# A decoder block with a mixture of experts on eight cores: the expert part without barriers around it, and with GpSimd's issues, the transposes and the final sums in another order

## The chip, the cores and the metric

The kernel runs on the 8 cores of one Trainium2 chip. Each core computes one sequence of the batch, with the same program and the same weights, and the cores exchange nothing. The time of a run is that of its slowest core, in microseconds. The profile is one profiled execution, read on its slowest core, core 5.

Two things make the cores differ: they share the chip's memory, and the tokens of each sequence choose their own experts, so the order of fetches in the expert part is data.

## The reference, cut to what matters

```python
h = modulate(rms_norm(x, norm1_g), shift1, scale1)          # x [2048, 2048] per core
proj = h @ w_in                                             # [2048, 5120]
y_a = gmlp_chunk_mixer(gelu(proj[:, :2048]), ...)           # chunks of 128, causal
y_b = short_conv_mixer(proj[:, 2048:], ...)                 # 3 taps
x = x + gate1 * (concat(y_a, y_b) @ w_out)
h = modulate(rms_norm(x, norm2_g), shift2, scale2)
# router: best of 4 groups, in it the best 2 of 8 experts; gates = p_group * softmax(2 values)
for each token and each of its 2 experts e:                 # 4096 pairs, 32 experts
    g, u = split(h_token @ w_gate_up[e])                    # [2048] @ [2048, 1024]
    y += gate * ((silu(g) * u) @ w_down[e])                 # [512] @ [512, 2048]
x = x + gate2 * y
out = modulate(rms_norm(x, norm_f_g), shift_f, scale_f)     # shift, scale: c_act @ w_ada_final
```

All shifts, scales and gates are silu(c) times w_ada or w_ada_final plus a bias.

## The kernel before, in words

The program has three parts, with a barrier (`phase(1)` and `phase(2)`, L227) behind the first and the second. At a barrier each of the five engines drains and then waits until all five have done so.

**The mixing part** (`sp_mix`, `pool_mix`, `act_mix`, `dve_mix`, `pe_mix`) makes the modulation vectors, normalizes and transposes x, multiplies by w_in, mixes, multiplies by w_out (groups ("o", t, og), 16 tiles of 128 tokens), and makes the second norm h2, which goes to DRAM (`h2_scr`, h_scr in the rows), as x1 does (`x1_scr`, x_scr in the rows). The router then picks two experts for each token (`dve_choose`). A pair's place in its expert's list is counted on TensorE (`pe_rank`, `dve_place`). GpSimd scatters the records (token, pair, gate) into `list_scr` with 32 indirect DMAs (L386), and `dve_units` works out, in tables of 47 x 47 and 47 x 32 numbers in every partition, which expert and which 256 rows of its list each of the 47 units takes. SyncE fetches expert 0's six pieces of weights into the stage buffers (L435).

**The expert part** (`sp_moe`, `pool_moe`, `act_moe`, `dve_moe`, `pe_moe`) runs 47 units, of up to 256 pairs each. A unit's weights are six pieces of 2 MB in float32: 0 to 3 are gate and up, 4 and 5 are down. GpSimd fetches them with indirect DMAs (L972, `pool_weights`) into six stage buffers, one for each piece. Where a unit has the same expert as the one before it, or nothing to do, its indices lie out of bounds and nothing is fetched: the stage buffer still holds the weights. Units with a fetch (31 of them besides expert 0) and units without one are spread over the 47. ScalarE casts one half of each piece to bf16 (L1018), VectorE the other (L1048), both two pieces ahead of use, into a ring of four. A stage buffer can be fetched into once its cast is done; a place of the ring once TensorE has used it.

TensorE does for unit u the four gate/up pieces (`pe_gate_up`, L1113, 32 matmuls for each piece), then transposes both blocks of tokens of unit u + 1 (`pe_turn`, L1098, 2 x 16, into the one PSUM tile psT), then the down product (`pe_down`, L1129, 8 groups of 4 into two PSUM tiles). ScalarE and VectorE copy psT out (L1024, L1054), ScalarE does silu (L1041), VectorE the product (L1076) and the scaling of the result (L1089). All engines work in order: VectorE and ScalarE take the cast of piece g + 2 ahead of the work on piece g.

GpSimd's queue in iteration u was: pieces 0, 1, 2 of unit u + 1; the gather of the tokens of unit u + 2 (L963); the scatter of the results of unit u - 1 (L980); pieces 3, 4, 5 of unit u + 1; the records of unit u + 4 (L954).

**The end part** adds the two results of each token on TensorE (L1219), adds x1, normalizes and modulates on VectorE (L1191, L1206, L1208), 16 tiles of 128 tokens. Tile t's result is written to DRAM from its place `ft` (L1173), and the place is then loaded with x1 of tile t + 4 (L1165): there are four places (`NEND`) for `ft` and four for `yy`.

## Time and profile before

| what | value |
| --- | --- |
| median of 3 runs (lowest, highest) | 2930.38 us (2922.7, 3045.78) |
| profiled execution, its time and its span | 2931.94 us, 2930.3 us (core 5) |
| spans of the eight cores | 2835.3 to 2930.3 us |
| granted TensorE clock of the cores | 0.915 to 0.925 |
| busy: PE, DVE, ACT, POOL | 75%, 48%, 31%, 24% |
| mixing part, to the last product with w_out and the counting | 0 to about 1208 us |
| last product with w_out done, first of the last eight scatters of records | 1187.3 and 1211.05 us |
| first and last gate/up matmul of the expert part | 1277.4 and 2720.5 us |
| last scatter of results, first load of the end part | 2731.2 and 2739.1 us |
| last write of the output issued | 2926.15 us |

How to read it. PE is TensorE's matmuls, PEld its weight loads, DVE VectorE, ACT ScalarE, POOL GpSimd, SP SyncE. A name with q behind it (SPq, POOLq) is the engine's sequencer. The share of busy time is a mean over three parts that have different limits, so each part has to be read in its own stretch. A row of a chain or of a timeline begins with its start and its duration in us; what stands in square brackets is the engine's idle time before it and what ended that. PEclk is the granted share of TensorE's clock, DMA share the mean busy share of the core's 16 DMA engines.

### The profile page before, as it was taken

To read this page: it belongs to the slowest core of one execution; us is meant where nothing else is said; L and a number is where in the kernel's file an instruction comes from. 1 tells how busy PE (TensorE), PEld (TensorE's weight loads), DVE (VectorE), ACT (ScalarE), POOL (GpSimd) and SP (SyncE) were. 2 spreads that over 40 slices of the span, in tenths; PEclk is the share of its full clock that TensorE was granted. 3 is DMA by queue.
4 is the path that set the end of the run, shared out by engine and by line. 5 is a ranking of instruction groups with operands and counts; after the bars stand their busy time and mean duration, and the time that the engine had idled before them with its cause. 6 is when DMAs were issued, how large, how long until landed. Compare 5 with 4: busy or idle time off the path is not lost.

```text
span 2930.3 us, 42945 instructions; the slowest of 8 cores (2835.3 to 2930.3 us)
## 1 busy us (share of the span) xinstructions
PE 2203.7 (75%) x15576; PEld 1388.2 (47%) x15576; DVE 1408.6 (48%) x2126; ACT 918.9 (31%) x922; POOL 710.4 (24%) x726
## 2 busy tenths in 40 slices
PE   0359999899995999258878787888777876878422
PEld 0346664444442544145556555565555554556200
DVE  0354544223332777634544555555445444545466
ACT  0352211000000222134444544444444443545111
POOL 0000000000000011244434444444443443443000
PEclk9999999999997999579999999999999999999755
DMA  9996776655648555768989688499898989987576
GB/s 178 207 197 98 114 116 100 106 98 93 116 73 208 173 148 147 217 192 290 352 276 352 223 265 260 147 325 335 275 350 291 344 292 317 356 289 289 193 280 243
DMA packets 108283, 654.01 MB, mean 223 GB/s; under 512 B 45248, under 2 KB 46000, under 8 KB 61616
## 3 DMA queue, kind: packets, MB, share of 16 engines
q0 software_dynamic: 89856, 537.43, 63.2%
q1 hardware_dynamic: 18224, 113.85, 12.4%
q8 instruction: 131, 2.15, 0.3%
q14 instruction: 72, 0.59, 0.1%
HBM read 921.75 MB, written 92.39 MB: 346 GB/s over the span
## 4 chain that ended last, share of the span: by engine, by line
PE 53%; DMA 27%; issue 7%; DVE 7%; SPq 2%; ACT 2%; another core or an unknown queue 2%; POOL 1%; POOLq 0%; DVEq 0%; ACTq 0%
PE ps L810 21%; PE ps L1113 15%; DMA thru<-w_down,widx 14%; PE ps L1129 6%; PE ps L868 4%; PE ps L821 3%; DMA big<-x 3%; PE psT L1098 2%; DVE ysb L1089 2%; DMA out<-ft 2%; SPq L411 2%; DMA thru<-w_ada 1%; DMA thru<-w_out 1%; DMA thru<-w_ada_final 1%
## 5 line engine op out<-in xcount | busy, mean ns | idle before, releaser
L1113 PE MATMUL ps<-hgT,ring 128*128 128x256 bf16 x4512 | 525.9, 276 | 34.7 <-issue 28.4
L1113 PEld LDWEIGHTS ps<-hgT,ring 128*128 128x128 bf16 x4512 | 443.8, 99 | 115.4 <-issue 51.1
L810 PE MATMUL ps<-turn,thru 128*128 128x512 bf16 x2048 | 453.2, 381 | 0.0
L1129 PE MATMUL ps<-ring,actT 128*128 128x512 bf16 x1136 | 302.1, 413 | 83.7 <-DVE ysb L1089 80.6
L972 POOL DMA_INDIRECT big<-w_gate_up,widx x188 | 200.7, 1068 | 533.2 <-ACT ring L1018 347.2
L1089 DVE SCALAR_TENSOR_TENSOR ysb<-ps,tk,thru 128x512 bf16<-128x512 f32 x376 | 274.8, 748 | 85.5 <-PE ps L1129 77.8
L810 PEld LDWEIGHTS ps<-turn,thru 128*128 128x128 bf16 x2048 | 197.8, 98 | 243.4 <-issue 14.4
L1018 ACT ACTIVATE ring<-big 128x2048 bf16<-128x2048 f32 x141 | 266.7, 1905 | 87.2 <-DMA big<-w_gate_up,widx 64.4
L1076 DVE TENSOR_TENSOR actT<-sg,ps 128x256 bf16<-128x256 f32 x188 | 79.2, 421 | 392.2 <-PE ps L1113 249.0
L1098 PE MATMUL psT<-identb,hgr 128*128 128x128 bf16 x1504 | 111.0, 233 | 192.9 <-DVE hgT L1054 82.1
L1129 PEld LDWEIGHTS ps<-ring,actT 128*128 128x128 bf16 x1136 | 109.9, 105 | 254.3 <-issue 177.9
L810 PE MATMUL ps<-thru,big 128*128 128x512 bf16 x768 | 178.3, 390 | 26.9 <-DMA thru<-w_out 26.9
L1098 PEld LDWEIGHTS psT<-identb,hgr 128*128 128x128 bf16 x1504 | 98.7, 104 | 201.0 <-issue 200.0
L1041 ACT ACTIVATE sg<-ps 128x256 f32<-128x256 f32 x188 | 71.1, 378 | 384.2 <-PE ps L1113 309.8
L1113 PE MATMUL ps<-hgT,thru 128*128 128x256 bf16 x1504 | 180.7, 276 | 11.1 <-issue 6.9
L1048 DVE CAST ring<-big 128x2048 bf16<-128x2048 f32 x141 | 172.8, 1227 | 20.4 <-DMA big<-w_gate_up,widx 19.8
L1024 ACT ACTIVATE hgT<-psT 128x1024 bf16<-128x1024 bf16 x94 | 96.1, 1022 | 231.4 <-PE psT L1098 128.0
L1113 PEld LDWEIGHTS ps<-hgT,thru 128*128 128x128 bf16 x1504 | 147.4, 99 | 38.0 <-issue 19.6
L1018 ACT ACTIVATE ring<-thru 128x2048 bf16<-128x2048 f32 x71 | 135.3, 1905 | 76.7 <-DMA thru<-w_down,widx 76.6
L972 POOL DMA_INDIRECT thru<-w_down,widx x94 | 101.3, 1078 | 233.1 <-ACT ring L1018 84.9
L1219 PE MATMUL ps<-yy,identb 128*128 128x512 bf16 x128 | 54.3, 601 | 121.4 <-DMA yy<-y_scr 118.9
L1054 DVE COPY hgT<-psT 128x1024 bf16<-128x1024 bf16 x94 | 65.0, 691 | 159.8 <-PE psT L1098 103.5
(165 smaller groups left out, 2514.5 us busy)
## 6 DMA issues: line engine op xcount, KB each, us to landing
thru<-w_ada POOLq DMA_DIRECT2D x48, 1024.0 KB, 14.8
thru<-w_in POOLq DMA_DIRECT2D x40, 512.0 KB, 7.4
big<-x SPq DMA_DIRECT2D x16, 1024.0 KB, 23.7
thru<-w_ada_final POOLq DMA_DIRECT2D x16, 1024.0 KB, 9.0
turn<-x SPq DMA_DIRECT2D x16, 1024.0 KB, 6.8
x_scr<-turn SPq DMA_DIRECT2D x16, 1024.0 KB
yy<-y_scr SPq DMA_DIRECT2D x16, 1024.0 KB, 9.8
ft<-x_scr SPq DMA_DIRECT2D x16, 1024.0 KB, 5.7
```

The source lines that it names most:

```text
L810: m = pe.matmul(b[:, :n], lhsT=lhsT, rhs=rhs, start=(k == 0), stop=(k == len(pairs) - 1))
L821: m = pe.matmul(b[0:1, :256], lhsT=cactb[:, k:k + 1], rhs=half[n % 2][:, k, :], start=(k == 0), stop=(k == KD - 1))
L868: m = pe.matmul(b, lhsT=h1T[:, k, t * 128:(t + 1) * 128], rhs=ring[:, s:s + 2, k, :], start=(k == 0), stop=(k == KD - 1))
L972: pool.indirect_dma_start(out=stage[i], out_offset=None, in_=rows, in_offset=bass.IndirectOffsetOnAxis(ap=widx[:, u, i:i + 1], axis=0), bo ...
L1018: act.activation(out=ring[g % NRING][:, :hp], in_=stage[g % NPC][:, :hp], func=AF.Copy).then_inc(cast_a, 1)
L1024: act.activation(out=hgT[n // 2 % 2][:, :hk, n % 2 * 128:(n % 2 + 1) * 128], in_=psT[:, :hk * 128].rearrange("p (k t) -> p k t", t=128), f ...
L1048: dve.tensor_copy(out=ring[g % NRING][:, hp:], in_=stage[g % NPC][:, hp:]).then_inc(cast_d, 1)
L1076: dve.tensor_tensor(out=actT[u % 2][:, i, :], in0=sg[i % 2][:], in1=psU[i % 2][:, :UT], op=ALU.mult).then_inc(act_done, 1)
L1089: dve.scalar_tensor_tensor(out=ysb[n % NY][:, cs], in0=psD[d % 2][:], scalar=tkf[:, n, 2:3], in1=gate2[:, cs], op0=ALU.mult, op1=ALU.mult) ...
L1098: m = pe.transpose(out=psT[:, k * 128:(k + 1) * 128], in_=hg[n % NHG][:, k * 128:(k + 1) * 128], identity=identb[:])
L1113: m = pe.matmul(bank[f % 2][:, :UT], lhsT=w[:, k, half * 128:(half + 1) * 128], rhs=hgT[u % 2][:, k, :], start=(k == 0), stop=(k == KD - 1))
L1129: m = pe.matmul(psD[d % 2][:], lhsT=actT[u % 2][:, k, b * 128:(b + 1) * 128], rhs=w[:, o, k, :], start=(k == 0), stop=(k == KE - 1))
```

## The change

- `phase(1)` and `phase(2)` go. All tiles of the expert and end part are now views of tiles of the mixing part (`hg`, the ring and `hgT` in `turn` and `tmp`, `tk` in `rows`), and each first use has its own waits (`tk_clear`, `units_ready`, `hg_clear`, `x1_out`, `h2_out`).
- `dve_units` works with one unit per partition instead of all units in each: tables of 2 x 79 numbers, then one matmul (group ("places",)) that hands the results to all partitions.
- The four token buffers are cleared by GpSimd ahead of the last four tiles' scatters, and the records' buffer by VectorE before the product with w_out.
- SyncE fetches pieces 0, 1, 2 of expert 0 when the last product with w_out is done, ahead of the last x1 and h2, and pieces 3, 4, 5 when the tokens of unit 0 have landed.
- GpSimd starts with the records of unit 0, pieces 0 to 2 and the tokens of unit 0. In iteration u its queue is now: pieces 0, 1, 2; records of u + 4; piece 3; tokens of u + 2; piece 4; results of u - 1; piece 5.
- The transposes for unit u + 1 stand behind the gate/up pieces 1 and 2 of unit u, and the copies of psT in the same places on ScalarE and VectorE.
- The end part has eight places for `ft` (in `big`, where the stage buffers are) and four for `yy`. The first eight x1 tiles are loaded as the last unit's stage buffers come free.

TensorE's queue around one unit, before (the first unit; psT<-identb,hgr are the transposes, actT the input of the down product):

```order
L1113 MATMUL ps<-hgT,ring 128x256 [waits cast_a,cast_d]
L1113 MATMUL ps<-hgT,ring 128x256 x31
L1113 MATMUL ps<-hgT,ring 128x256 [waits cast_a,cast_d,silu_done]
L1113 MATMUL ps<-hgT,ring 128x256 x15
L1113 MATMUL ps<-hgT,thru 128x256 [waits cast_a,cast_d,silu_done]
L1113 MATMUL ps<-hgT,thru 128x256 x15
...
L1098 MATMUL psT<-identb,hgr 128x128 [waits hg_full2,hgT_a,hgT_b]
L1098 MATMUL psT<-identb,hgr 128x128 x15
L1098 MATMUL psT<-identb,hgr 128x128 [waits hg_full3,hgT_a,hgT_b]
...
L1129 MATMUL ps<-ring,actT 128x512 [waits act_done,cast_a,cast_d]
```

and of the change (the same unit; hgr and the ring are now parts of `turn`, actT of `tmp`):

```order
L1126 MATMUL ps<-turn 128x256 [waits cast_a,cast_d]
L1126 MATMUL ps<-turn 128x256 x31
L1111 MATMUL psT<-identb,turn 128x128 [waits hg_full2,hgT_a,hgT_b]
L1111 MATMUL psT<-identb,turn 128x128 x15
L1126 MATMUL ps<-turn 128x256 [waits cast_a,cast_d,silu_done]
L1126 MATMUL ps<-turn 128x256 x15
...
L1111 MATMUL psT<-identb,turn 128x128 [waits hg_full3,hgT_a,hgT_b]
...
L1126 MATMUL ps<-turn,thru 128x256 [waits cast_a,cast_d,silu_done]
L1126 MATMUL ps<-turn,thru 128x256 x15
...
L1144 MATMUL ps<-turn,tmp 128x512 [waits act_done,cast_a,cast_d]
```

The two transposes no longer stand next to each other, and the down product now follows directly on the last gate/up group, whose product it needs.

GpSimd's queue in one iteration, before:

```order
L972 DMA big<-w_gate_up,widx 128x4096 [waits cast_a,cast_d] x3
L963 DMA hgr<-h_scr,tk 128x2048 [waits tk_full0,htr_done]
L963 DMA hgr<-h_scr,tk 128x2048
L980 DMA y_scr<-ysb,tk 4096x2048 [waits y_done] x2
L972 DMA big<-w_gate_up,widx 128x4096 [waits cast_a,cast_d]
L972 DMA thru<-w_down,widx 128x4096 [waits cast_a,cast_d] x2
L954 DMA tk<-list_scr,rowidx 128x4 x2
```

and of the change, its start of the expert part and one iteration:

```order
L956 DMA rows<-list_scr,rowidx 128x4 [waits scattered,tk_clear,units_ready]
L976 DMA big<-w_gate_up,widx 128x4096 [waits units_ready,w_pre0]
L965 DMA turn<-h_scr,rows 128x2048 [waits hg_clear,h2_out0,h2_out1,tk_full0]
L976 DMA big<-w_gate_up,widx 128x4096 [waits w_pre3]
L976 DMA thru<-w_down,widx 128x4096 [waits w_pre5]
...
L976 DMA big<-w_gate_up,widx 128x4096 [waits cast_a,cast_d] x3
L956 DMA rows<-list_scr,rowidx 128x4 x2
L976 DMA big<-w_gate_up,widx 128x4096 [waits cast_a,cast_d]
L965 DMA turn<-h_scr,rows 128x2048 [waits tk_full0,htr_done]
L976 DMA thru<-w_down,widx 128x4096 [waits cast_a,cast_d]
L984 DMA y_scr<-turn,rows 4096x2048 [waits y_done] x2
```

The tokens and the results have moved behind piece 3 and piece 4, and in front of the first fetch for unit 1 there are now the waits for expert 0's own pieces 3 to 5.

The diff without the moved indentation, cut to its core:

```diff
-FAR = 1.0e6
+FAR = 8192.0
-NEND = 4
+NEND, NYY = 8, 4
...
+        hg = [turn[:, D * j:D * (j + 1)] for j in range(NHG)]
+        wring = [turn[:, 8192 + PIECE * j:8192 + PIECE * (j + 1)] for j in range(NRING - 1)] + [thru[:, 5 * PIECE:6 * PIECE]]
...
                 for ti in range(NT):                              # pool_mix
+                if ti == NT - TPQ:
+                    pool.wait_ge(mm_done, plan.number["o", NT - 1, 3])
+                    for j in range(NHG):
+                        pool.memset(hg[j], 0.0).then_inc(hg_clear, 1)
                     pool.wait_ge(place_ready, 2 * (ti // TPQ + 1))
...
                 for t in range(NT):                               # sp_mix
+                if t == NT - 1:
+                    sp.wait_ge(mm_done, plan.number["o", NT - 1, 3])
+                    sp_first(0, 3)
                     sp.wait_ge(x1_done, t + 1)
...
-                sp.wait_ge(mm_done, plan.number["o", NT - 1, 3])
-                for i in range(NPC):
-                    sp.dma_start(out=stage[i], in_=...).then_inc(w_pre, 16)
+            for j in range(2):
+                sp.wait_ge(hg_full[j], 16)
+            sp_first(3, NPC)
...
+            pe.wait_ge(diag_ready, 1)
+            pe_group(("places",), 2 * NU, [(onesb[:], diag.rearrange("p w u -> p (w u)"))])
-            phase(1)
...
-                pool.wait_ge(hg_clear, NHG + 1)                   # pool_moe
-                for u in range(4):
+            pool.wait_ge(tk_clear, 1)
+            pool.wait_ge(units_ready, 1)
+            pool_table(0)
+            pool.wait_ge(units_ready, 3)
+            for i in range(3):
+                pool_weights(0, i)
+            pool.wait_ge(hg_clear, NHG)
+            for j in range(2):
+                pool.wait_ge(h2_out[j], 16 * NT // 2)
+            pool_tokens(0)
+            for u in range(1, 4):
                     pool_table(u)
-                for u in range(2):
-                    pool_tokens(u)
-                pool.wait_ge(w_pre, 16 * NPC)
-                for i in range(NPC):
+            pool_tokens(1)
+            for i in range(3, NPC):
                     pool_weights(0, i)
                 for u in range(NU):
-                    if u + 1 < NU:
-                        for i in range(3):
-                            pool_weights(u + 1, i)
-                    if u + 2 < NU:
+                for i in range(NPC):
+                    if i == 3 and u + 4 < NU:
+                        pool_table(u + 4)
+                    if i == 4 and u + 2 < NU:
                         pool_tokens(u + 2)
-                    if u >= 1:
+                    if i == 5 and u >= 1:
                         pool_out(u - 1)
                     if u + 1 < NU:
-                        for i in range(3, NPC):
                             pool_weights(u + 1, i)
-                    if u + 4 < NU:
-                        pool_table(u + 4)
...
+                if i in (1, 2) and u + 1 < NU:                     # act_moe, dve_moe alike
+                    act_hgT(2 * u + 1 + i)
...
+                if f in (1, 2) and u + 1 < NU:                     # pe_gate_up
+                    pe_turn(2 * u + 1 + f)
...
-            phase(2)
+        ft = [bigf[:, D * j:D * (j + 1)] for j in range(NEND)]
+        yy = [thru[:, 4096 * j:4096 * (j + 1)].rearrange("p (k d) -> p k d", k=2) for j in range(NYY)]
+            for ti in range(NEND):                                # sp_end
+                if ti % 2 == 0:
+                    sp_left(ti // 2)        # waits for the last unit's casts of piece ti // 2
+                sp_x1(ti)
```

## Rows read from the trace of the kernel before

**Rows 1.** The page: span, and the chain's shares by engine.

```profile
span 2930.3 us, 42945 instructions; the slowest of 8 cores (2835.3 to 2930.3 us)
...
PE 53%; DMA 27%; issue 7%; DVE 7%; SPq 2%; ACT 2%; another core or an unknown queue 2%; POOL 1%; POOLq 0%; DVEq 0%; ACTq 0%
```

**Rows 2.** Busy time by stretches of the expert part; last columns: PEclk, DMA share, GB/s.

```profile
1278.00:1357.00 79.00, 67.20 (x526) 49.62 (x524) 35.20 (x46) 37.89 (x32) 35.48 (x31) 0.93 0.96 329
1370.00:1484.00 114.00, 95.44 (x735) 68.11 (x733) 56.08 (x72) 49.56 (x42) 47.52 (x44) 0.96 0.99 342
1484.00:1497.00 13.00, 6.96 (x34) 3.48 (x35) 6.45 (x9) 7.94 (x7) 4.43 (x5) 0.74 0.19 50
...
1851.00:1872.00 21.00, 17.07 (x134) 11.27 (x133) 13.38 (x18) 12.19 (x10) 7.52 (x8) 1.00 0.03 2
...
2546.00:2570.00 24.00, 19.80 (x149) 13.56 (x150) 12.18 (x17) 11.83 (x11) 10.62 (x11) 1.00 1.01 419
```

**Rows 3.** Chain of waits from the scatter of the records to the first gather.

```profile
1221.96 11.66 DMA list_scr<-recs,place
1233.70 4.24 POOLq L227
...
1238.49 1.76 DVE hgr L1059
...
1249.17 2.33 DMA tk<-list_scr,rowidx
...
1258.05 5.40 DMA hgr<-h_scr,tk
```

**Rows 4.** Timeline of the start: first transpose, first cast, first fetch for unit 1.

```profile
1263.59 1.86 PE L1098 MATMUL psT<-identb,hgr 128*128 128x128 bf16 x16 [55.10 <-DMA hgr<-h_scr,tk]
1277.99 1.03 POOL L972 DMA_INDIRECT big<-w_gate_up,widx  x1 [7.63 <-ACT ring L1018]
```

**Rows 5.** Timeline between the last landing of a run of fetches and the next fetch.

```profile
1486.45 1.91 ACT L1018 ACTIVATE ring<-thru 128x2048 bf16<-128x2048 f32 x1 [3.61 <-DMA thru<-w_down,widx]
...
1488.54 1.02 ACT L1024 ACTIVATE hgT<-psT 128x1024 bf16<-128x1024 bf16 x1
...
1495.65 0.99 POOL L972 DMA_INDIRECT big<-w_gate_up,widx  x1 [2.93 <-ACT ring L1018]
```

**Rows 6.** Timeline of TensorE in a unit that waits for no weights, and in the last one.

```profile
2669.02 1.05 PE L1098 MATMUL psT<-identb,hgr 128*128 128x128 bf16 x16 [1.43 <-ACT hgT L1024]
...
2672.88 1.89 PE L1129 MATMUL ps<-ring,actT 128*128 128x512 bf16 x8 [1.08 <-DVE ysb L1089]
...
2721.44 1.89 PE L1129 MATMUL ps<-ring,actT 128*128 128x512 bf16 x8 [0.99 <-DVE actT L1076]
```

**Rows 7.** Chain of waits from the last result to the end part, and a turn in it.

```profile
2731.17 2.10 DMA y_scr<-ysb,tk
2733.46 5.61 POOLq L227
...
2803.54 9.02 DMA out<-ft
2812.62 5.72 DMA ft<-x_scr
```

**Rows 8.** Groups of instructions of the end part: busy us, mean ns; idle, what ended it.

```profile
L1191 DVE TENSOR_TENSOR ft<-ps,ft 128x512 f32<-128x512 f32 x64 | 39.7, 683 | 73.8 <-DMA ft<-x_scr 71.2 <-PE ps L1219 2.7
L1206 DVE SCALAR_TENSOR_TENSOR ft<-ft,rstd,big 128x2048 f32<-128x2048 f32 x16 | 37.6, 2352 | 0.6
L1208 DVE TENSOR_TENSOR ft<-ft,big 128x2048 f32<-128x2048 f32 x16 | 36.7, 2292 | 0.6
```

**Rows 9.** Timeline: the end part's first matmul and its first sum; by stretch, its later half.

```profile
2747.03 3.35 PE L1219 MATMUL ps<-yy,identb 128*128 128x512 bf16 x8 [17.48 <-DMA yy<-y_scr]
2749.99 2.48 DVE L1191 TENSOR_TENSOR ft<-ps,ft 128x512 f32<-128x512 f32 x4 [19.58 <-DMA ft<-x_scr]
...
2800.00:2931.00 131.00, 35.30 (x80) 10.22 (x78) 85.32 (x90) 23.25 (x34) 6.90 (x13) 0.58 0.71 257
```

1793 lines of the change are left out of this document (896 added, 897 removed).

## The prediction

> **What bounds the kernel now.** The page's chain gives 53% of the span to TensorE and 27% to DMA [rows 1]. That is a mean over three parts, so I read each part in its own stretch, and in this order: the table by stretches, the chain at the two barriers, the timeline of single units.
>
> The mixing part (to 1208 us) is hardly touched; I take nothing from it. Two small constants less are loaded at its start; I cost that at nothing, because x and w_ada are waited for long after them.
>
> The expert part is bound by two things in turn [rows 2]. Fetches come in runs, of one to three units with a fetch. In a run the DMA share is 0.96 to 0.99 and a run of three takes 114 us at 342 GB/s: there the DMA queue is the bound, and TensorE's share is lower than its work allows. Behind a run comes a stretch of 10 to 21 us in which the share is low (0.03 and 0.19 in the rows): nothing is fetched, and the next run starts when a stage buffer is cast. I cut the part from 1278 to 2731 us at these changes and found 14 runs: seven of three units (110 to 121 us), four of one (39 to 46 us), and three of two (79, 80 and 68 us). Where runs are short, TensorE is the bound.
>
> The end part takes 197 us from the last landed result (2733.3) to the end [rows 7, 1]. In its steady state each 22.5 us brings two tiles, and in that loop stand 9.02 us for an output to land and 5.72 us for x1 to be loaded into the same place [rows 7]. VectorE sits idle 71 us for x1 [rows 8].
>
> **The change, part by part.**
>
> *Start of the expert part.* Between the last scatter's landing (1233.6) and the first gather of tokens (1258.05) stand the barrier (4.24 and 0.6 us), four clears of 1.76 us and one short one (1238.5 to 1247.1, 8.6 us, and 0.7 to the first load), and eight loads of records, of 1.26 us each [rows 3]. The change leaves two loads and three gate/up issues of the same 1.26 us (out of bounds, so nothing moves): 6.3 instead of 10.2 us. That is 4.8 + 9.3 + 3.9 = 18 us. The first gather is then issued at 1240.1 and TensorE's first transpose moves from 1263.6 to 1245.6 [rows 3, 4].
>
> But the next run of fetches sets what follows, not this transpose. Before, the first fetch for unit 1 left at 1277.99 [rows 4]. Now it stands behind expert 0's pieces 3 to 5, which SyncE asks for only when both blocks of tokens have landed, at about 1247. 6.3 MB at 342 to 419 GB/s [rows 2] are 15 to 18.4 us, with about 2 us to land as in the 2.33 and 2.10 us rows [rows 3, 7]: 1264 to 1267. The first fetch leaves at 1266 to 1268, 10 to 12 us sooner. The scatter's landing itself took 11.66 us while expert 0's 12.6 MB were under way [rows 3]; now only half of it is, and earlier. A small indirect load took 2.33 us [rows 3], so up to 9 us more may come off. On the other side SyncE's load of gate2 is now queued behind these pieces and VectorE waits for it before its third cast: at worst this eats half of the gain. Ends: 5 and 21 us; I take **12**, nearest to the sum without the scatter's share.
>
> The shorter unit tables cost nothing before, being covered by the scatter, and cost nothing now. The clears on GpSimd, 7 us at VectorE's price and 14 at twice that, lie in the 23 us between the last product with w_out and the scatter at 1210.
>
> *Handover between runs.* The last piece of a run was cast from 1486.45; the next fetch left at 1495.65 [rows 5]: 9.2 us. In between ScalarE does the cast (1.91), silu (0.37), two copies of psT of 1.02 us with TensorE's second transpose between them, and the cast that frees the buffer. With the transposes done earlier the copies and that wait (from 1488.64 to 1492.91) go: 4.3 us. Behind every run of two or three, save the last, the DMA queue is the bound on both sides, so these count in full: 9 handovers x 4.3 = 39 us. I discount that. In most saturated stretches this core moves about 340 GB/s, in some 419 [rows 2]; whatever holds it at 340 is most likely the other cores' fetches, and their pauses shrink as well. A pause less costs its neighbour (419 - 342)/419 = 0.18 to 0.24 of itself. 39 x 0.76 = **29 us**; ends 0 and 39.
>
> *Units bound by TensorE.* About 13 units (1628 to 1892 and 2620 to 2731 us, 375 us at 28) wait for no weights. In one of these TensorE idles 1.43 us between the transposes for the copy and 1.08 us in the down product, because VectorE is at a cast [rows 6]. Interleaved, the first goes. But the transposes covered the wait for the last product: in the last unit, which has none behind it, TensorE idles 0.99 us there [rows 6]. The down product starts sooner relative to VectorE's cast and loses about 0.8 less. 1.43 - 0.99 + 0.8 = 1.2 us, x 13 = **16 us**; ends 0 and 20. Piece 3's issue is up to 3 us earlier, behind 2 instead of 4 other issues; in a saturated queue this is worth nothing, and I take nothing.
>
> What is late next in the unit: the casts of pieces 4 and 5 now stand behind the copies of psT, 3 to 4 us later than before, and piece 4 and 5 are fetched that much later. Their buffers are refilled once a unit either way, and the queue holds four other pieces, so I cost it at nothing; without that cover it is 3 us in each of 31 units.
>
> *End part.* The barrier goes: last landing 2733.3, first load issued 2739.14 before, 2733.6 now, 5.5 us. The first sum waited for x1 until 2749.99 though the first matmul ran at 2747.03, 7.9 us behind the load [rows 9]; x1 is now there. First sum at 2741.8, 8 us sooner. From there to the last write were 176 us. With eight places VectorE is no longer held by x1: a tile costs it 4 x 0.683 + 2.35 + 2.29 [rows 8] and 0.3 of small ones, less overlap, 7.5 us; 16 x 7.5 = 120 and 3 for the first square: 123 us, 53 less. Together 61. But the DMA must keep up: 16 yy, 16 outputs and 8 x1 of 1.05 MB are 42 MB. The later half ran at share 0.71 and 257 GB/s [rows 9], that is 362 GB/s if full: 116 us and 8 for the ends. The two bounds nearly meet, and I take off 7 us: **54**. Ends: 61, and 34 if the 257 GB/s stay (163 us instead of 197).
>
> **The sum.** 12 + 29 + 16 + 54 = 111 us. The profiled execution took 2931.94, which is 1.6 us over the median of the three runs, so no correction: 2931.9 - 111 = **2821 us**.
>
> **The rivals.** *The expert part is bound by bandwidth throughout (0.17).* Then shorter pauses are paid back by slower runs, the handovers give nothing and units about half: 12 + 0 + 8 + 54 = 74, 2858 us. For it: 14 runs at 0.96 to 0.99 and two plateaus, 342 and 419. Against it: the pauses between runs sum to some 200 us of 1453. The Trainium skill (HBM Reference, Specifications) has two cores share one domain, about 425 GB/s for one alone and 358 for each of two. The trace agrees with the two plateaus, 419 and 342 GB/s. By that page a run of three would take 114 x 342/358 = 109 us with both cores streaming, an estimate.
>
> *The end part stays bound by DMA (0.12).* 34 instead of 54 us: 2841.
>
> *The start gives nothing (0.08):* gate2 and pieces 3 to 5 are late enough to hold unit 0, 2833.
>
> *More than I count (0.12):* the scatter lands 8 us sooner, handovers undiscounted, the end part at VectorE's pace: 20 + 39 + 16 + 61 = 136, 2796.
>
> *Slower: the tokens come late (0.03).* The gather now stands behind piece 3, some 5 us later, and is needed 7 us behind the unit's start instead of 15. It queues behind up to four pieces of 6.1 us each, 25 us, and has about 31. If another piece gets ahead of it, TensorE waits at the first transpose, in order, ahead of gate/up piece 2. It decides from (111 + 59)/31 = 5.5 us in each unit with a fetch; at 7 us, 31 x 7 - 111 puts the time at 3038. Against it: in a saturated queue piece 3 lands just ahead of the tokens, and TensorE needs it anyway.
>
> *It brings less than a measurement can tell, from several of these together (0.08):* 2885.
>
> **How the numbers follow.** Forecast 0.40, rivals as given. The likeliest is 2821 us. The range takes in both bandwidth cases and the better one with a margin: 2785 to 2864; outside are the last two rivals and the tails of the others, about 0.19. A measurement of this kernel tells about 2% from no change, so faster is below 2872. All cases but the last two lie there, less a tenth of the first: 0.86; within 2% 0.10; slower 0.04.
>
> **What the changed profile would show.** Start: the first fetch for unit 1 at 1258 to 1272, waiting for SyncE's piece 5. Handovers: pauses of the DMA of 8 to 9 us instead of 11 to 13 behind long runs, ScalarE going from silu straight into a cast. Units without a wait at 26 to 27 us. TensorE idle about 1 us for the product ahead of each down product. End part: no idle time of VectorE for x1, 7.5 to 8 us for a tile, about 143 us behind the last result. Wrong would be: TensorE idle for tokens ahead of a transpose, runs longer than 121 us, or an end part at 10 us a tile.

## The result: 0.972 of the time, 30 us short of the forecast

The changed kernel took 2892.81 us (median of 10 runs, 2835.72 to 3112.14), the kernel before beside it 2935.97 (10 runs). The ratio is **0.9723 [0.967, 0.9776]**; on the 2930.4 us of the runs shown before that is 2849 us, 81 us less, where the forecast had 111 less and a range from 2785 to 2864. So the gain is 66 to 97 us by the interval, and 14 to 45 us of the forecast are missing. The two medians lie closer together than the ratio because in some runs, the profiled one of the changed kernel among them, the cores of one half of the chip are disturbed: the ratio leaves these runs out, and that profile is read on its cores 0 to 3 only. The view of spans and granted clocks of the cores:

```profile
core 3: 2818.1 us, clock 0.921
...
core 5: 2988.9 us, clock 0.906
...
die 0 (median of its cores): 2800.8 us, clock 0.927
die 1 (median of its cores): 2880.6 us, clock 0.919
```

The same four cores took 2835.3 to 2915.4 us before (median 2891.6) and 2762.0 to 2818.1 now. I cut both traces on each core at four events. Means of cores 0 to 3, in us, with the forecast (for the slowest core) beside them:

```
                                            before   after   change   forecast
last scatter issued -> first gate/up            51      23      -28
first gate/up -> last down product            1426    1422       -4
both together (start, handovers, units)       1477    1445      -32   -12-29-16 = -57
last down product -> end                       202     148      -55   -54
```

The end came as forecast. The 25 us that are missing here are missing in the expert part. That figure is good to some 15 us: ft4, gate2_early and pool_back (below) change little or nothing in the expert part, and on the same four cores the way from the scatter to the last down product takes 1427, 1445 and 1442 us in their profiles, against 1445 here and 1477 before. There is one profile of the kernel before, too.

The view by stretches of core 3: the expert part, the end part, its middle, and one run of two fetches (columns as in [rows 2]).

```profile
1239.00:2675.00 1436.00, 1170.15 (x8992) 827.92 (x8992) 739.54 (x935) 669.89 (x561) 617.92 (x549) 0.92 0.89 306
2675.00:2818.10 143.10, 49.73 (x130) 14.68 (x128) 117.05 (x130) 34.98 (x49) 10.39 (x18) 0.63 0.84 307
2690.00:2800.00 110.00, 49.44 (x128) 14.68 (x128) 103.63 (x119) 32.68 (x45) 7.00 (x13) 0.64 0.91 341
...
1476.00:1557.00 81.00, 68.48 (x563) 50.73 (x561) 44.53 (x56) 39.14 (x34) 37.47 (x34) 0.98 0.98 334
```

In the middle of the end part VectorE is busy 103.6 of 110 us and the DMA share is 0.91 at 341 GB/s: the two bounds meet, as the prediction had it. In the groups of the end part (busy us, mean ns; idle, what ended it) VectorE's wait of 71.2 us for x1 [rows 8] is gone:

```profile
L1221 DVE TENSOR_TENSOR big<-ps,big 128x512 f32<-128x512 f32 x64 | 40.4, 683 | 19.3 <-PE ps L1251 19.2
```

**The start.** The chain of waits on core 3 answers [rows 3]. The scatter now lands 2.12 us behind its last issue, where it took 11.66; the records take 2.38 and the gather 4.22. Then SyncE asks for pieces 3 to 5, and they are 24.09 us on the way.

```profile
1215.77 2.12 DMA list_scr<-recs,place
...
1220.39 2.38 DMA rows<-list_scr,rowidx
...
1228.05 4.22 DMA turn<-h_scr,rows
...
1233.18 24.09 DMA thru<-w_down
```

The timeline shows what this did to unit 0: VectorE's third cast waited 21.86 us for gate2, which is queued behind those pieces, and TensorE waited for VectorE.

```profile
1232.21 1.87 PE L1111 MATMUL psT<-identb,turn 128*128 128x128 bf16 x16 [19.72 <-DMA turn<-h_scr,rows]
...
1259.97 1.34 DVE L1061 CAST turn<-big 128x2048 bf16<-128x2048 f32 x1 [21.86 <-DMA thru<-modv_scr]
...
1261.56 6.29 PE L1126 MATMUL ps<-turn 128*128 128x256 bf16 x32 [8.52 <-DVE turn L1061]
```

Unit 0 takes 42.6 us (29.2 before on the same core). TensorE starts 28 us sooner and loses 13 of them at once. The first fetch for unit 1 leaves 7 to 12 us sooner behind the last scatter's issue (54.5, 54.8, 52.1 and 50.7 us before on cores 0 to 3, 45.8, 42.7, 41.6 and 43.5 now), as the forecast had it (10 to 12). What counts is when the first run of fetches is done: 5 to 6 us sooner on cores 0, 2 and 3 and 10 on core 1 (before 141, 131, 132 and 141 us for cores 0, 2, 3 and 1, now 135, 126, 126 and 131).

**Units that wait for no weights.** The timeline of TensorE in one of them (core 3) answers [rows 6]. The idle time ahead of the second transpose is gone, the wait for the last product is the 1.00 us that was expected, and the unit takes 25.4 us instead of 26.7.

```profile
1361.16 1.06 PE L1111 MATMUL psT<-identb,turn 128*128 128x128 bf16 x16
1362.05 3.66 PE L1126 MATMUL ps<-tmp,turn 128*128 128x256 bf16 x32
1365.55 1.06 PE L1111 MATMUL psT<-identb,turn 128*128 128x128 bf16 x16
1366.44 3.66 PE L1126 MATMUL ps<-tmp,turn 128*128 128x256 bf16 x32
1371.09 1.89 PE L1144 MATMUL ps<-turn,tmp 128*128 128x512 bf16 x8 [1.00 <-DVE tmp L1090]
```

**A handover.** The timeline behind the last piece of a run (core 3) answers [rows 5].

```profile
1340.02 1.91 ACT L1026 ACTIVATE turn<-thru 128x2048 bf16<-128x2048 f32 x1 [2.95 <-DMA thru<-w_down,widx]
1341.83 0.37 ACT L1055 ACTIVATE rt<-ps 128x256 f32<-128x256 f32 x1
1342.10 1.90 ACT L1026 ACTIVATE turn<-big 128x2048 bf16<-128x2048 f32 x1
...
1343.26 8.42 PE L1144 MATMUL ps<-turn,tmp 128*128 128x512 bf16 x24 [3.88 <-DVE tmp L1090]
...
1345.11 1.01 POOL L976 DMA_INDIRECT big<-w_gate_up,widx  x1 [0.27 <-issue]
...
1350.42 1.22 DVE L1061 CAST thru<-big 128x2048 bf16<-128x2048 f32 x1
...
1352.42 0.99 POOL L976 DMA_INDIRECT big<-w_gate_up,widx  x1 [6.31 <-ACT turn L1026]
...
1355.11 1.22 DVE L1061 CAST turn<-big 128x2048 bf16<-128x2048 f32 x1
...
1357.10 0.99 POOL L976 DMA_INDIRECT big<-w_gate_up,widx  x1 [3.69 <-DVE turn L1061]
```

ScalarE goes from silu straight into the cast, and piece 0 leaves 5.1 us behind the start of the last cast instead of 9.2: the 4.1 us are there. But piece 1 leaves at 12.4 us and piece 2 at 17.1; in [rows 5]'s handover they left at 13.0 and 17.7. Piece 1 waits for VectorE's half of its cast (1350.42), which stands behind evictions of the down product, VectorE's reading of its results out of PSUM. The mean over 34 such handovers on cores 0 to 3 in each kernel says the same: pieces 0, 1, 2 and 3 left at 9.2, 13.3, 17.9 and 25.8 us before and leave at 5.1, 12.0, 16.6 and 21.1 now. So one piece leaves 4.1 us sooner and the next two only 1.3. The stretches behind piece 0:

```profile
1343.00:1349.00 6.00, 5.74 (x14) 2.05 (x15) 2.72 (x4) 2.80 (x2) 2.84 (x2) 0.51 0.39 115
1349.00:1361.00 12.00, 11.21 (x82) 7.66 (x81) 7.86 (x10) 4.48 (x4) 4.35 (x4) 1.00 0.86 286
```

I then measured every cycle from one pause of the DMA to the next, on the cores whose cycles can be paired one to one (the bytes between two pauses agree within 1%):

```
core   cycles   mean pause, us   all cycles, us   us a cycle   GB/s outside pauses
 2       13      10.4 -> 6.4      1201 -> 1173       -2.2         347 -> 340
 3        9      11.3 -> 7.1      1038 -> 1017       -2.3         348 -> 342
```

In these two profiles the pause is 4.0 to 4.2 us shorter, and half of that comes back as a slower run. How much comes back isn't firm: the profile of ft4, whose expert part is the changed kernel's line by line, cut in the same way on cores 0, 2 and 3, has the pause some 4 us shorter too, but cycles 2.9 to 3.2 us shorter, at 338 to 344 GB/s outside the pauses; in that of gate2_early the cycles of cores 2 and 3 are only 0.6 and 0.8 us shorter, at 335 and 337 GB/s.

### The profile page after: what moved, and what is told of

It is laid out like the page before. It is cut to its first block, busy times and chain, and to the rows that moved or that the text cites. A ratio compares the mean times of both kernels' runs of the same rounds, so it can differ in the third digit from the quotient of the medians.

```text
span 2988.9 us, 42965 instructions; the slowest of 8 cores (2762.0 to 2988.9 us)
## 1 busy us (share of the span) xinstructions
PE 2293.0 (77%) x15577; PEld 1411.1 (47%) x15577; DVE 1389.5 (46%) x2112; ACT 913.0 (31%) x922; POOL 735.5 (25%) x730
## 4 chain that ended last, share of the span: by engine, by line
PE 60%; issue 12%; DMA 10%; DVE 7%; another core or an unknown queue 5%; ACT 3%; SPq 2%; DVEq 0%; ACTq 0%; POOL 0%; POOLq 0%
PE ps L820 21%; PE ps L1126 20%; PE ps L1144 8%; PE ps L878 4%; DVE turn L1102 3%; PE ps L831 3%; DMA big<-x 3%; PE psT L1111 2%; DMA thru<-w_ada 1%; SPq L416 1%; DMA thru<-w_out 1%; DMA thru<-w_ada_final 1%; ACT turn L1026 1%; DMA rbb<-rb 1%
## 5 line engine op out<-in xcount | busy, mean ns | idle before, releaser
L1144 PE MATMUL ps<-turn,tmp 128*128 128x512 bf16 x1136 | 308.4, 423 | 162.4 <-DVE tmp L1090 127.8
L1126 PE MATMUL ps<-turn 128*128 128x256 bf16 x2304 | 323.5, 301 | 73.6 <-issue 70.4
L1126 PE MATMUL ps<-tmp,turn 128*128 128x256 bf16 x2208 | 305.2, 296 | 62.5 <-issue 62.1
L1102 DVE SCALAR_TENSOR_TENSOR turn<-ps,rows,thru 128x512 bf16<-128x512 f32 x376 | 277.5, 749 | 129.0 <-PE ps L1144 108.6
L1126 PEld LDWEIGHTS ps<-turn 128*128 128x128 bf16 x2304 | 243.7, 107 | 151.4 <-issue 99.1
L1026 ACT ACTIVATE turn<-big 128x2048 bf16<-128x2048 f32 x141 | 266.7, 1908 | 155.3 <-PE ps L1144 113.2
L1126 PEld LDWEIGHTS ps<-tmp,turn 128*128 128x128 bf16 x2208 | 229.0, 106 | 130.8 <-issue 84.0
L1144 PEld LDWEIGHTS ps<-turn,tmp 128*128 128x128 bf16 x1136 | 111.1, 106 | 349.7 <-issue 281.9
L1061 DVE CAST turn<-big 128x2048 bf16<-128x2048 f32 x141 | 173.7, 1232 | 23.2 <-DMA big<-w_gate_up,widx 16.3
L1026 ACT ACTIVATE turn<-thru 128x2048 bf16<-128x2048 f32 x71 | 135.1, 1902 | 3.4 <-DMA thru<-w_down,widx 3.4
```

Source lines behind the costliest of these rows:

```text
L1026: act.activation(out=wring[g % NRING][:, :hp], in_=stage[g % NPC][:, :hp], func=AF.Copy).then_inc(cast_a, 1)
L1061: dve.tensor_copy(out=wring[g % NRING][:, hp:], in_=stage[g % NPC][:, hp:]).then_inc(cast_d, 1)
L1102: dve.scalar_tensor_tensor(out=ysb[n % NY][:, cs], in0=psD[d % 2][:], scalar=tkf[:, n, 2:3], in1=gate2[:, cs], op0=ALU.mult, op1=ALU.mult) ...
L1126: m = pe.matmul(bank[f % 2][:, :UT], lhsT=w[:, k, half * 128:(half + 1) * 128], rhs=hgT[u % 2][:, k, :], start=(k == 0), stop=(k == KD - 1))
L1144: m = pe.matmul(psD[d % 2][:], lhsT=actT[u % 2][:, k, b * 128:(b + 1) * 128], rhs=w[:, o, k, :], start=(k == 0), stop=(k == KE - 1))
```

## The experiments

There are two theories on the missing 25 us. **Theory 1, the core's own waits:** the queue is still starved at the start of a run, because pieces 1 and 2 leave no sooner. **Theory 2, the shared rate:** a pause of one core is the neighbour's fast stretch, so shorter pauses mean slower runs. And for each part of the change there is the question whether it carries its share. Turns_back, pool_back, ft4 and gate2_early ran on one chip, nofetch_before, nofetch_after, half_cores and casts_paired on a second, and half_before, after_again, all_early and early_paired on a third. A ratio is to the kernel before on the same chip; the kernel before's profile is always the one in front.

That profile has a limit. In its cores 0 to 3 a unit without a wait takes 26.72 us, and in its cores 4 to 7 most take about 28; the granted clock is 1.0 in them on cores 4, 5 and 7, and the reason isn't known. Where it is compared on cores 4 to 7, the difference holds more than the change.

**turns_back** puts the transposes and their copies behind the last gate/up piece again.

```diff
-                if f in (1, 2) and u + 1 < NU:
-                    pe_turn(2 * u + 1 + f)
+                if u + 1 < NU:                      # behind pe_gate_up(u)
+                    for n in (2 * u + 2, 2 * u + 3):
+                        pe_turn(n)
```

> The change with the transposes and the copies of psT put back behind the last gate/up piece of a unit (one part undone). The theory that fetches and bandwidth bound most units: only the units that wait for no weights lose, about 1.3 us each; a unit without a fetch goes from 25.4 back to 26.7 us, the cycles of units with a fetch stay as long as they are, the expert part (first gate/up to last down product) grows by 10 to 20 us, and the time is 0.976 to 0.980 of before. The rival, that the interleaved transposes gave what was forecast for handovers and units (45 us): the expert part grows by 40 us or more and the time is 0.985 to 0.99.

Measured: 2860.82 us, ratio 0.9794 [0.9688, 0.9901]. From the scatter to the last down product cores 0 to 3 take 1462, 1492, 1449 and 1498 us (mean 1475, before 1477, changed kernel 1445); the end part takes 148. The ratio is that of the first theory, but its interval holds the rival's as well, and the 31 us by which the part from the first gate/up on grows (1422 to 1453) lie between the two. The mean span of cores 0 to 3, median of the runs, is 2814 us, against 2795 for the changed kernel and 2872 for the one before. So some 20 to 30 us of the gain go with the interleaved transposes, and that is about all that the expert part gained. The new start is still there (22 to 23 us from the scatter to the first gate/up), but what it brings is lost again in the units: from the first gate/up on this kernel takes 26 us more than the kernel before. 14 of these are unit 0 (41.0 to 44.5 us on cores 0 to 3), as in the changed kernel; the other 12 are within what profiles differ by. In a handover piece 0 leaves at 9.2 us again.

**pool_back** gives GpSimd its old order of issues within a unit.

```diff
-                for i in range(NPC):
-                    if i == 3 and u + 4 < NU:
-                        pool_table(u + 4)
...
+                if u + 1 < NU:
+                    for i in range(3):
+                        pool_weights(u + 1, i)
+                if u + 2 < NU:
+                    pool_tokens(u + 2)
```

> The change with GpSimd's queue in an iteration as before (pieces 0 to 2, tokens, results, pieces 3 to 5, records). If the DMA queue is what bounds the runs of fetches, the place of piece 3 in it is worth nothing: 0.970 to 0.975 of before, the expert part within 5 us. If the earlier piece 3 keeps the queue from running dry where a run begins, or if the later tokens (TensorE waits 20 to 40 us for them in the change) cost something, it moves by 10 us one way or the other: 0.976 or more if piece 3 matters, 0.968 or less if the tokens do.

Measured: 2912.14 us, without a ratio that could be given, so only its profile counts: spans of 2768.6 to 2830.4 us on cores 0 to 3, and 1431, 1463, 1413 and 1461 us from the scatter to the last down product (mean 1442). The order of the issues is worth nothing in all that these runs can tell. But under that nothing lie two things of opposite sign. The new order makes the tokens late. In the changed kernel TensorE waits for them ahead of a transpose in 15 to 18 units, 2 us in the mean and up to 5.3. The group of core 3 in the expert part:

```profile
L1111 PE MATMUL psT<-identb,turn 128*128 128x128 bf16 x1472 | 101.2, 224 | 39.8 <-DMA turn<-h_scr,rows 39.8
```

It is 33.5 to 51.7 us on cores 0 to 3, and 1.3 to 4.2 with the old order. On the other side, the old order has the two loads of records, of 1.27 us each, between piece 5 and the next unit's piece 0, and in a handover piece 0 leaves at 7.6 us (34 handovers on cores 0 to 3) where it leaves at 5.1 in the changed kernel. So 2.5 of the 4.1 us that the prediction gave to the transposes need the new order too.

**ft4** takes the eight places for final sums back to four and leaves the new order of loads.

```diff
-NEND, NYY = 8, 4
+NEND, NYY = 4, 4
```

> The change with four places for final sums instead of eight. If the places are what made the end part shorter: from the last down product to the end 180 to 195 us instead of 137 to 151, with VectorE idle for x1 again, and 0.985 to 0.990 of before. If the barrier and the early loads of x1 did it: within 10 us of the change's 145 us, 0.972 to 0.976.

Measured: 3002.52 us, ratio **1.0325 [1.0174, 1.0477]**, slower than the kernel before (by the lower end of the interval less than 2%). The expert part is unharmed (1391 to 1455 us from the scatter to the last down product on cores 0 to 3); the end part takes 302 to 308 us on all eight cores, twice the 148 of the changed kernel and 100 more than with the old code. All my expectations missed this. The chain of waits of core 3 shows a loop of one tile:

```profile
2672.24 6.90 DMA thru<-y_scr
2679.37 3.58 PE ps L1251 x8
2683.85 2.36 DVE big L1236
2689.09 4.19 DMA out<-big
2693.77 6.91 DMA thru<-y_scr
```

and by stretch its end part:

```profile
2644.00:2948.00 304.00, 52.70 (x130) 16.01 (x128) 120.61 (x130) 34.91 (x49) 10.52 (x18) 0.55 0.39 152
```

The DMA share is 0.39, so nothing is saturated. SyncE works in order. In the new `sp_end` it loads yy of tile t, then waits for the output of tile t + 2 - NEND before x1 of tile t + 2. With four places that is the output of tile t - 2, and yy of tile t + 1 stands behind the wait: load, matmuls, norm, output and next load follow each other, 21.5 us a tile. With eight places the output waited for is that of tile t - 6, long since written. So the gain of the end part is not "more buffers" as such but the distance of the tile waited for, and the new order needs it. Eight places with the old order were not run.

**gate2_early** lets SyncE load gate2 ahead of its wait for unit 0's tokens; the load at its old place goes.

```diff
+            sp.dma_start(out=gate2, in_=modv_d[3].partition_broadcast(128)).then_inc(gate2_in, 16)
             for j in range(2):
                 sp.wait_ge(hg_full[j], 16)
             sp_first(3, NPC)
...
-            sp.dma_start(out=gate2, in_=modv_d[3].partition_broadcast(128)).then_inc(gate2_in, 16)
```

> The change with SyncE's load of gate2 ahead of its wait for the tokens of unit 0, and so ahead of expert 0's pieces 3 to 5. In the change the first unit's gate/up part takes 33 us on core 3, because VectorE waits 21.9 us for gate2. The theory that gate2 holds unit 0: its gate/up part falls to 20 us or less. Whether that helps the end: if expert 0's pieces 3 to 5 and the first fetches for unit 1 set the pace anyway, unit 1 starts at most 5 us sooner and the time stays at 0.970 to 0.974; if not, unit 1 starts 10 us sooner and the time is 0.967 to 0.969.

Measured: 2835.07 us, ratio 0.9741 [0.9665, 0.9817]. Unit 0 takes 36.2 to 39.8 us on cores 0 to 3 (37.8 to 43.5 in the changed kernel): 2.7 us less in the mean, not the 13 that it had become longer. Its gate/up part falls from between 28 and 34 us to between 23.5 and 28, not to the 20 of the expectation. The rest of the wait is for pieces 3 to 5, as all_early below shows.

**nofetch_before and nofetch_after** have every weight index out of bounds, so their output isn't the reference's. The edit of nofetch_after:

```diff
+            step(dve.tensor_scalar(out=same[:, 0:1], in0=same[:, 0:1], scalar1=0.0, scalar2=1.0, op0=ALU.mult, op1=ALU.add))
             step(dve.scalar_tensor_tensor(out=val[:, 1:2], in0=same[:, 0:1], scalar=FAR, in1=cn[:, 0:1], op0=ALU.mult, op1=ALU.add))
```

In nofetch_before the same is done to `far`, the table with the same use.

> The kernel before with every unit's weight index out of bounds, so that all 47 units run with the weights of expert 0 and nothing is fetched (the output is not that of the reference). It measures the pace that the engines alone would keep. In units without a wait the trace of before shows 26.7 us (14.1 gate/up, 3.2 transposes, 9.5 down), so the part from the first gate/up to the last down product should take 46 x 26.7 + 23 = 1251 us instead of 1398 to 1439 on cores 0 to 3. All theories expect this; if it comes out above 1280, units have a bound that is neither TensorE nor a fetch.

> The changed kernel with every weight index out of bounds, as above (the output is not that of the reference). Its units without a wait take 25.4 us, so 46 x 25.4 + 23 = 1191 us for the same part instead of 1386 to 1443, and 60 us less than the kernel before without fetches. Theory 1 (in the units with fetches the queue decides, so 1.3 us a unit shows only where none is fetched): the full 60 us appear here although the expert part of the whole kernel is shorter by under 10 us. Rival (the interleaved transposes bring 1.3 us only in some units, and cost it elsewhere whatever the fetches do): 30 us or less.

Measured on cores 4 to 7: 1255 to 1256 us from the first gate/up to the last down product before (one run); 1204, 1212, 1225 and 1215 in the changed kernel. By stretches, 1100 us of core 4, the changed kernel first:

```profile
1300.00:2400.00 1100.00, 998.17 (x8269) 741.94 (x8310) 686.42 (x863) 617.29 (x522) 633.32 (x513) 1.00 0.11 30
```

```profile
1300.00:2400.00 1100.00, 956.82 (x7868) 709.77 (x7908) 637.87 (x823) 595.01 (x494) 606.01 (x495) 1.00 0.11 29
```

8269 against 7868 matmuls in the same time are 5.1% more, which is 26.7/25.4. The change makes each unit 1.3 us shorter (most of units 1 to 45 of core 4 take 25.42 us) and the first one 6 to 14 us longer; 42 us are left in the mean (1256 to 1214). In the whole kernel the same part is 4 us shorter on cores 0 to 3. (On cores 4 to 7, after_again below against the kernel before, it is 26, but that difference isn't clean, as said above.) So fetches add 170 us to the kernel before (1426 - 1256) and 208 us to the changed one (1422 - 1214), if cores 0 to 3 whole are set against cores 4 to 7 without fetches.

**half_cores** lets cores 1, 3, 5 and 7 of the changed kernel fetch nothing; **half_before** does the same to the kernel before, by its table `wrow`. The edit of half_cores:

```diff
     m["x"] = np.ascontiguousarray(inputs["x"][b], dtype=np.float32)
+    if b % 2 == 1:
+        m["pid"] = m["pid"] + np.where(np.arange(10) >= 4, 1e6, 0.0)[None].astype(np.float32)
```

> The changed kernel, with the weight indices of cores 1, 3, 5 and 7 out of bounds by a larger constant in their table of partition numbers: these four fetch nothing and run all units with the weights of expert 0 (their output is not that of the reference), cores 0, 2, 4 and 6 are as they were. Theory 2 (the rate within a run of fetches is set by what the neighbours fetch): cores 0 and 2 stream at about 419 GB/s instead of 342, a run of three takes 93 instead of 114 us, and their expert part falls from 1423 and 1386 us to 1280 to 1330. Theory 1 alone (the runs are held back by the core's own waits, piece 1 of a run standing behind VectorE's evictions): the expert part of cores 0 and 2 stays within 30 us of 1423 and 1386.

> The kernel before, with the weight indices of cores 1, 3, 5 and 7 out of bounds: these four fetch nothing (their output is not that of the reference), the other four are as they were. With it the change can be priced without a neighbour that fetches. In the changed kernel treated in the same way cores 4 and 6 took 1249 and 1257 us from the first gate/up to the last down product, at 416 GB/s in their runs of fetches. Theory 2 (the pauses that the change shortens were the neighbours' fast stretches, so the gain of the expert part was paid back): here, without neighbours, the change is worth far more than the 4 us that it brought in the whole kernel; cores 4 and 6 of this kernel take 1300 to 1340 us, 50 us or more above the changed one. Theory 1 alone (the queue runs dry behind piece 0 in the changed kernel as much as before): 1249 + 60 for the units - 15 for the longer first unit, so at most 1295, and with the handovers worth nothing.

Measured from the first gate/up to the last down product: cores 4 and 6 of the changed kernel took 1249 and 1257 us, of the kernel before 1270 and 1265 (one run, on another chip). With fetching neighbours the same cores took 1419 and 1425 us in the changed kernel (after_again), and 1428 and 1457 in the kernel before. By stretches, runs of fetches on core 4: first the changed kernel with quiet neighbours, then the changed kernel whole (after_again).

```profile
1399.00:1495.00 96.00, 87.47 (x744) 66.50 (x745) 57.25 (x73) 49.96 (x44) 55.23 (x45) 1.00 1.01 416
```

```profile
1385.00:1440.00 55.00, 46.08 (x376) 33.89 (x376) 28.47 (x37) 23.48 (x21) 23.65 (x21) 0.97 1.00 335
```

At a DMA share of 1.0 in both, the rate is 416 and 335 GB/s. So the rate is set by the other cores' fetches, and they cost the expert part 168 to 170 us in the changed kernel. All four odd cores were quiet at once, so the runs don't tell which of them it is. The Trainium skill (HBM Reference, Specifications) has about 425 GB/s for a core that streams alone and 358 for each of two; these runs agree with the first and lie 6% under the second.

But theory 2's own number failed: it wanted 1300 to 1340 us for half_before, and it took 1265 to 1270. From the scatter to the last down product the change is worth 48 and 31 us on cores 4 and 6 without neighbours, and 32 in the mean of cores 0 to 3 with them. A quiet neighbour does not clearly give the missing gain back. The paired cycles don't decide it either: without neighbours 12 cycles of core 4 fall by 2.9 us each, at an unchanged rate outside pauses (406 and 409 GB/s), but 12 cycles of core 6 by 1.9; with them it was 2.2 and 2.3 on cores 2 and 3, and up to 3.2 in the profile of ft4. That a shorter pause is paid back by slower runs is so an argument from the two rates, 416 and 335 GB/s, and not shown by itself. One more reason why the whole falls so little without neighbours can be worked out: at 12.6 MB in 30.3 us (416 GB/s) a fetch is slower than a unit of 25.4 us by 4.9, of 26.7 us by 3.6. A faster unit meets the queue sooner.

**casts_paired** lets VectorE cast its halves of the next unit's pieces 0 and 1 ahead of the evictions.

```diff
-                if g + LEAD < NG_:
+                if g + LEAD < NG_ and i != 5:
                     dve_cast(g + LEAD)
+                if i == 4 and g + LEAD + 1 < NG_:
+                    dve_cast(g + LEAD + 1)
```

> The changed kernel, but VectorE casts its halves of the next unit's pieces 0 and 1 one behind the other, ahead of the four evictions of the first down half, instead of piece 1 behind them. At the start of a run of fetches piece 1 then leaves about 6 us behind piece 0 instead of 7.3, or, where evictions held it, up to 5 us sooner than now. Theory 1 (the handover brought nothing because piece 0 alone left sooner and the queue ran dry behind it): 9 to 14 runs start 3 to 5 us sooner in full, expert part 30 to 60 us shorter, ratio 0.955 to 0.962. Theory 2 (a pause less is paid back by a slower run, since neighbours share the rate): expert part within 15 us of before's, ratio 0.968 to 0.976. Slower than the changed kernel, 0.98 or more, if the earlier cast, waiting for a piece not yet landed, holds the evictions and with them TensorE's down products.

Measured: 2986.11 us, again without a ratio. On cores 4 to 7 the median spans are 2807, 2801, 2797 and 2762 us, the changed kernel's on another chip 2836, 2826, 2836 and 2769. That could be the chip, so the paired casts were measured once more beside the changed kernel:

**after_again** is the changed kernel, **all_early** asks for gate2 and pieces 3 to 5 without waiting for the tokens, **early_paired** is all_early with the paired casts.

```diff
-            for j in range(2):                                # all_early
-                sp.wait_ge(hg_full[j], 16)
+            sp.dma_start(out=gate2, in_=modv_d[3].partition_broadcast(128)).then_inc(gate2_in, 16)
             sp_first(3, NPC)
```

> The changed kernel itself once more, as the control for the other two on the same chip. The ratio measured for it was 0.9723 [0.967, 0.9776]; all theories expect the same within 0.005.

> The changed kernel, but SyncE asks for gate2 and for pieces 3 to 5 of expert 0 without waiting for unit 0's tokens. In the changed kernel unit 0 takes 38 to 44 us instead of 29, because VectorE waits for gate2 and for its casts behind pieces 3 to 5, which are asked for late; gate2 alone ahead of the wait brought unit 0 to 36 to 40. Theory A (unit 0 is long because pieces 3 to 5 come late): unit 0 takes 26 to 30 us and all later fetches leave up to 12 us sooner, of which neighbours take a part back: 6 to 12 us less than the changed kernel, ratio to it 0.996 to 0.998. Theory B (the same 6.3 MB are only moved into the scatter and the gather of tokens, which then land later): scatter to first gate/up longer by 8 to 12 us, and nothing gained.

> all_early together with VectorE's paired casts (casts_paired). On the undisturbed die casts_paired was 25 us a core below the changed kernel, measured on another chip. Theory 1 (piece 1 held behind VectorE's evictions costs each run of fetches some 3 to 5 us, of which a quarter is paid back): 15 to 30 us below all_early, so a ratio to before of 0.955 to 0.965. Theory 2 in full (nothing can be won by earlier fetches while both cores of a pair stream): as all_early within 5 us.

```
               ratio to before             mean span of cores 4 to 7, median of the runs
after_again    0.9687 [0.9561, 0.9813]     2781 us
all_early      0.9677 [0.9531, 0.9823]     2779 us
early_paired   0.9657 [0.9451, 0.9863]     2770 us
```

All_early did both things that were expected: unit 0 fell from 39.7 to 41.5 us to 27.1 to 30.6, and the way from the scatter to the first gate/up rose from 22 to 26 us to 36 to 42 (cores 4 to 7). Nothing is left. Its chain of waits on core 4 beside that of after_again:

```profile
1221.02 18.24 DMA list_scr<-recs,place
...
1241.80 10.07 DMA rows<-list_scr,rowidx
```

```profile
1230.17 2.57 DMA list_scr<-recs,place
...
1235.27 2.34 DMA rows<-list_scr,rowidx
```

The same scatter of a few kilobytes lands in 2.57 us where three pieces were asked for ahead of it, 18.24 us where six were, and 11.66 in the kernel before (its core 5), which also asks for six. So theory B holds, and the two-part fetch of the change is right: it keeps the pieces out of the way of the small transfers on the critical path.

The paired casts are worth 9 us of 2779 on the same chip (cores 4 to 7), under the 15 to 30 that theory 1 expected; five of the six runs lie just below the lowest of all_early's eight (2767 to 2771 against 2771 and more). They do what they are for: in a handover on cores 4 to 7 piece 1 leaves at 6.8 us instead of 11.8, and piece 2 at 15.2 instead of 16.5. But a cycle becomes only 0.6 us shorter for it (core 4, 1163 to 1156 us over 12), where the expectation had 3 to 5. So theory 1's number failed too, and no run here gives the missing 25 us back. Early_paired's ratio is the lowest of all, but its interval holds that of the changed kernel; I can't call it faster.

## Why the prediction was right or wrong

**End part, 54 us: right.** It was 49 to 58 us on cores 0 to 3. Its reason was half the truth. The eight places work because of SyncE's order, as ft4 shows, and the prediction never asked what the yy loads stand behind.

**Start, 12 us: too high, 5 to 10 measured.** The first half was right and more: TensorE starts 28 us sooner, since the scatter lands in 2.12 us and not in 11.66, the share that I had left out. The step that failed is the arrival of pieces 3 to 5: taken at 15 to 18.4 us and 2 to land, they took 24.09 on core 3 (19.8 to 24.1 on cores 0 to 3), with the tokens of unit 1 asked for beside them. Why so long I didn't test. The two errors nearly cancel, so it is in part luck that the first fetch for unit 1 left 7 to 12 us sooner, about as forecast. The size of gate2's "worst case" (half of the gain lost) came true, 13 of 28 us, but gate2 alone is 2.7 of them.

**Handovers, 29 us: about two thirds of it, and not firmly.** The sum was 9 x 4.3 x 0.76 = 29, or 3.3 us each. (From 342 and 419 GB/s the discount is 0.18 to 0.23; the 0.24 doesn't come out of the rows, which is half a microsecond.) The 4.3 was right in size (pauses 4.0 and 4.2 us shorter on cores 3 and 2), but its reason was again half the truth: 2.5 of it needs the records' loads out of the way, as pool_back shows, and the prediction gave all of it to the transposes. A cycle became 2.2 and 2.3 us shorter on these two cores, and 0.6 to 3.2 over the profiles of the same expert part. The prediction priced the handover by piece 0 alone, and pieces 1 and 2 leave 1.3 us sooner. The discount was sensible: with 335 GB/s beside fetching neighbours and 416 beside quiet ones, a shorter pause of both would be worth 2 - 416/335 = 0.76 of itself, and 0.76 x 4.2 is 3.2. The other 1 us may be the starved start, of which the paired casts return 0.6, or no more than the difference between two profiles. This split is worked out, not shown. The rival "bound by bandwidth throughout" named the right place and went too far: it left the handovers nothing.

**Units bound by TensorE, 16 us: 1.3 us a unit was right, their number wrong.** Nofetch shows the 1.3 us in units 1 to 45. In the whole kernel they last only where no fetch follows closely. The tail of the expert part, which I had priced wholly by TensorE, went from 318 to 315 us on core 3 and from 117 to 111 on core 2. At 25.4 us a unit the last fetches are no longer hidden: units 36 to 45 of core 3 took 27, 27, 27, 27, 31, 37, 27, 27, 27, 27 us before and 25, 26, 26, 25, 33, 32, 25, 25, 28, 34 now, 280.9 and 280.1 us in all. The resource that had slack at 26.7 us had none at 25.4, and the prediction checked this for the runs but not for the units between them.

**What the prediction did not see in TensorE's time.** The groups of TensorE in the expert part of core 3 (mean ns a matmul): the down products and the transposes of the kernel before, and then the down products now. The transposes now stand above, under pool_back.

```profile
L1129 PE MATMUL ps<-ring,actT 128*128 128x512 bf16 x1135 | 294.6, 406 | 64.2 <-DVE ysb L1089 61.2 <-DVE actT L1076 1.0
...
L1098 PE MATMUL psT<-identb,hgr 128*128 128x128 bf16 x1472 | 114.1, 240 | 182.9 <-DVE hgT L1054 150.1 <-ACT hgT L1024 32.8
```

```profile
L1144 PE MATMUL ps<-turn,tmp 128*128 128x512 bf16 x1136 | 318.5, 433 | 195.4 <-DVE tmp L1090 140.8 <-DVE turn L1102 53.9
```

The down products take 24 us more (11 on core 2), 433 ns each instead of 406, and the transposes 13 us less, 224 ns instead of 240; turns_back has 409 ns for the down products. Where a unit waits for its last piece, TensorE used to wait between its two transposes, and the second transpose came first behind the wait; now the wait, up to 8.8 us (140.8 us in 47 units), stands ahead of the down product. The granted clock is 0.51 in the 6 us behind such a wait in the row above, near the lower of its two levels, 1.2 GHz. The group at 1343.26 takes 8.42 us for 24 matmuls, and eight take 1.89 in a unit without a wait. So the slow stretch behind a wait now falls on other work. TensorE's busy time in the whole expert part of core 3 is 21 us longer (1149.1 before, 1170.2 now), and how much of that lies on the path is open. At the handovers the two kernels hardly differ: in the first 12 us of the down product the granted clock is 0.76 before and 0.72 now in the first cycle, 0.71 and 0.70 in the next.

**The rivals.** The one on the other side (tokens late) came in small: TensorE waits for tokens 33.5 to 51.7 us on cores 0 to 3, in 15 to 18 units, where the prediction had named TensorE idle for tokens as a sign of being wrong. It had feared 7 us in each of 31 units; it is up to 5.3 in half of them, and taking it away (pool_back) gave nothing that could be told, so most of it probably stood beside another wait. Of "the start gives nothing", 0 us, and my 12, the 5 to 10 measured lie nearer to 12 on one core and between the two on three. "The end part stays bound by DMA" was wrong.

**The whole.** The time fell into the range; the gain is below the sum by the missing part. That part is made up of the start (2 to 7 us), the handovers, and the units that were counted as bound by TensorE; how it divides between the last two the runs don't settle, nor how much of it is the difference between one profile and the next.

## What to carry to other kernels

Price a shorter pause by when the whole next run is flowing, not by when its first transfer leaves: list the waits of transfers 2 and 3 as well, and all that stands in the issuing queue ahead of the first. Before you explain a difference of 1% between two profiles, take a second profile of the same code: here it moved the expert part by 18 us. When units get shorter, look again at what was just hidden at the old pace. And before reordering the loads of an in-order queue, write down for each load which older result it now stands behind; the same order was worth -55 us with eight places and +100 with four.

## What the runs showed of the hardware that I had not expected

In the rows above, a scatter and a load of records, of a few kilobytes each, cost 2.1 to 2.6 us where 6.3 MB had been asked for earlier, and 10.07 to 18.24 us where it was 12.6 MB, though these large loads were asked for by SyncE and the small transfers by GpSimd. A core at full DMA share moves 416 GB/s while the odd cores are quiet and 335 while they fetch, and in the changed kernel that alone is 168 to 170 us of 2850. And the wait that a reordering moves takes its slow matmuls along: with the wait ahead of them the down products take 433 instead of 406 ns in the mean, and the transposes that it left 224 instead of 240.
